# Two-ahead weight sums ahead of the down tiles' low parts on GpSimd, in an eight-core macaron decoder step

**Profiler page.** One profiled execution on the slowest core, in us unless ns is written; L12 is line 12 of the kernel. 1 busy time (PEld: TensorE's weight loads), 2 busy tenths in 40 slices (PEclk: granted clock), 3 DMA queues, 4 the chain that ended last, 5 costly groups with the idle time before them and its releaser, 6 DMA issues.

```text
span 1354.8 us, 21949 instructions; the slowest of 8 cores (1087.0 to 1354.8 us)
## 1 busy us (share of the span) xinstructions
PE 1224.1 (90%) x8532; PEld 1120.7 (83%) x8532; DVE 833.8 (62%) x1362; ACT 482.9 (36%) x834; POOL 569.9 (42%) x425
## 2 busy tenths in 40 slices
PE   4799999999996898899899998699989899999997
PEld 3688888888884887888788888699987788999997
DVE  4756566656668467665665656876623877665443
ACT  3533333333334433434343323232425666502001
POOL 3656566656666586864566644200003333001000
PEclk6799999999998899999999999799999899999999
DMA  5323233333321322232222216566322112698980
GB/s 136 93 80 102 91 102 102 102 96 102 101 93 32 116 86 80 94 93 79 77 94 94 94 60 195 167 188 204 109 90 82 47 63 94 202 325 253 293 265 17
DMA packets 49729, 162.39 MB, mean 120 GB/s; under 512 B 6992, under 2 KB 9424, under 8 KB 49616
## 3 DMA queue, kind: packets, MB, share of 16 engines
q1 hardware_dynamic: 46176, 158.40, 37.7%
q10 hardware_dynamic: 3440, 2.48, 0.6%
HBM read 159.17 MB, written 1.70 MB: 119 GB/s over the span
## 4 chain that ended last, share of the span: by engine, by line
PE 75%; DVE 10%; issue 5%; POOL 4%; ACT 3%; DMA 1%; SPq 0%; DVEq 0%; ACTq 0%; POOLq 0%
PE ps L2605 30%; PE ps L2622 13%; PE ps L3512 8%; PE ps L3055 7%; PE ps L3041 6%; PE ps L3029 5%; PE ps L3641 3%; DVE low L2489 2%; DVE first_x L2697 1%; DMA raw<-in_w_tiles 1%; PE ps L3579 1%; DVE xop_low L2567 1%; POOL wb_low L2996 1%; ACT gh L2682 1%; DVE taps_l L3123 1%
## 5 line engine op out<-in xcount | busy, mean ns | idle before, releaser
L2605 PE MATMUL ps<-xop_high,high 128*128 128x256 f32 x1232 | 355.6, 289 | 37.6 <-DVE low L2489 24.8
L2605 PE MATMUL ps<-xop_low,high 128*128 128x256 f32 x1232 | 353.0, 287 | 0.0
L2605 PE MATMUL ps<-xop_high,low 128*128 128x256 f32 x1232 | 352.9, 286 | 0.0
L2605 PEld LDWEIGHTS ps<-xop_high,high 128*128 128x128 f32 x1232 | 241.0, 196 | 41.6 <-DVE low L2489 22.5
L2605 PEld LDWEIGHTS ps<-xop_low,high 128*128 128x128 f32 x1232 | 241.1, 196 | 1.2 <-issue 0.5
L2605 PEld LDWEIGHTS ps<-xop_high,low 128*128 128x128 f32 x1232 | 240.8, 195 | 0.0
L2489 POOL TENSOR_TENSOR low<-raw,high 128x512 fp32r<-128x512 f32 x88 | 121.7, 1404 | 275.0 <-ACT high L2480 275.0
L2489 DVE TENSOR_TENSOR low<-raw,high 128x512 fp32r<-128x512 f32 x220 | 194.9, 903 | 17.8 <-ACT high L2480 8.2
L2480 ACT CAST high<-raw 128x512 fp32r<-128x512 f32 x308 | 169.2, 618 | 92.9 <-POOL raw L2463 76.8
L2622 PE MATMUL ps<-gh,dhigh 128*128 128x512 f32 x352 | 150.6, 428 | 56.4 <-DVE first_x L2697 26.1
L2622 PE MATMUL ps<-gl,dhigh 128*128 128x512 f32 x352 | 145.0, 412 | 0.0
(11 more groups left out here) (228 smaller groups left out, 2256.6 us busy)
## 6 DMA issues: line engine op xcount, KB each, us to landing
raw<-in_w_tiles SPq DMA_DIRECT2D x86, 512.0 KB, 4.4
draw<-in_w_tiles SPq DMA_DIRECT2D x44, 512.0 KB, 4.8
tail_k<-in_w_tiles SPq DMA_DIRECT2D x40, 512.0 KB, 5.9
wb_raw<-in_w_tiles SPq DMA_DIRECT2D x31, 512.0 KB, 5.0
tail_b<-in_w_tiles SPq DMA_DIRECT2D x30, 512.0 KB, 5.8
wc_raw<-in_w_tiles SPq DMA_DIRECT2D x23, 512.0 KB, 4.5
tail_c<-in_w_tiles SPq DMA_DIRECT2D x20, 512.0 KB, 5.8
wa_raw<-in_w_tiles SPq DMA_DIRECT2D x18, 512.0 KB, 5.2
```

What stands on the lines that cost most here:

```text
L2605: mm = pe.matmul(product_region(J, p), w(J, UNIT_OF[p])[:, rows], x[:, p, kb, :], start=(p in (0, 2, 3) and kb == 0 and k == 0), stop=(kb ...
```

**Old kernel.**

| what | value |
|---|---|
| time, median of 3 runs | 1358.66 us (1354.19 to 1448.63) |
| the profiled execution | 1356.82 us, span of the slowest core (7) 1354.8 us |
| spans of cores 0 to 3, 4 to 7 | 1087.0 to 1098.5 us, 1350.3 to 1354.8 us |
| granted TensorE clock, core 7 | 0.956 of full speed |
| TensorE busy | 1224.1 us (90%) |
| VectorE, ScalarE, GpSimd busy | 833.8 (62%), 482.9 (36%), 569.9 us (42%) |
| TensorE's waits in the first 870 us for `low` (L2489), `u` (L2641), `dlow` (L2502) | 24.8 (longest 15.0), 12.7 (longest 5.0), 10.2 us (longest 6.6) |
| the same for the adds (L2697) | 26.1 us in 21 waits, first set; 19.8 us in 13 waits, second |
| load of a raw half tile, issue to landing | 512 KB, 4.4 us median |

**Task.**

```python
def swiglu_half(x, w_up, w_down):
    gate, up = jnp.split(jnp.einsum('btd,df->btf', x, w_up), 2, axis=-1)
    return jnp.einsum('btf,fd->btd', jax.nn.silu(gate) * up, w_down)

def decoder_layer(x, ...):
    x = layer_norm(ALPHA * x + 0.5 * swiglu_half(x, w_ff1_up, w_ff1_down), ln1_g, ln1_b)
    h = x @ w_in                     # q | k | v | conv_in | gates
    y_a = stick_breaking(q, k_all, v_all) @ w_proj_a
    y_b = conv_module(conv_in) @ w_proj_b
    x = layer_norm(ALPHA * x + (g_a * y_a + g_b * y_b) @ w_out, ln2_g, ln2_b)
    x = layer_norm(ALPHA * x + 0.5 * swiglu_half(x, w_ff2_up, w_ff2_down), ln3_g, ln3_b)
```

**Change tried.** GpSimd's list in a group becomes: the four sums of tile `J + 2`, then the low parts of the down pair `G`, then the low pair of `J + 2`, then sums and low pair of `J + 3`. Before it was: low pair of `J + 1`, down pair, sums and low pair of `J + 2`, sums of `J + 3`. ScalarE rounds a tile one further ahead and in another order (`HIGH_ORDER`), and rounds the down pair at the head of the odd tile. VectorE adds the eight down blocks without weight work between them; that work goes to the up tiles. The token preparation of the second set waits product by product and is spread otherwise over the adds and combines; the norm's centring and scaling of the first set are cut in pieces of two blocks among the combines, and in the near stage the first key tile's low part is made ahead of the second convolution block. The diff, shortened:

```diff
@@ -2407,6 +2407,7 @@
         def late_program():
 
             X_BANK = [0, 3]
+            HIGH_ORDER = (0, 4, 5, 3, 1, 2, 6)
             KEY_BLOCKS = 2 * GROUP // P
 
             def raw_unit(J, pos):
@@ -2481,7 +2482,7 @@
 
             def low_weights(eng, J, p):
 
-                eng.wait_ge(L["w_high"], 7 * J + p + 1)
+                eng.wait_ge(L["w_high"], 7 * J + (HIGH_ORDER.index(p) if J else p) + 1)
                 if p in (0, 1, 4):
                     eng.wait_ge(L["w_sum"], 4 * J + {0: 3, 1: 4, 4: 4}[p])
                 elif p in (3, 5):
...
-            def x_free(eng, t):
+            def x_free(eng, t, p):
                 if t:
-                    eng.wait_ge(L["up_used"], 7 * FT)
+                    eng.wait_ge(L["up_used"], 7 * (FT - 1) + p + 1)
 
...
-            def norm_centre(dve, t, mean):
+            def norm_centre(dve, t, mean, some=range(KB)):
                 if t:
                     dve.wait_ge(L["l_mean"], 2)
                 else:
                     dve.wait_ge(L["l_moved"], 1)
-                for kb in range(KB):
+                for kb in some:
                     dve.wait_ge(L["acc"], KB * (FG * (t + 1) - 1) + kb + 1)
                     dve.tensor_tensor(acc(t)[:, kb, :], acc(t)[:, kb, :], mean, ALU.subtract).then_inc(L["l_cent"], 1)
 
@@ -2758,10 +2760,10 @@
                 act.wait_ge(L["l_cent"], KB * (t + 1))
                 act.activation(lnr[:, :], lns[:, :], ACT.Exp, scale=-0.5).then_inc(L["l_rstd"], 1)
 
-            def norm_scale(dve, t):
+            def norm_scale(dve, t, some=range(KB)):
                 dve.wait_ge(L["l_rstd"], t + 1)
                 dve.wait_ge(L["const_in"], 16 * len(SHARED_CONSTS))
-                for kb in range(KB):
+                for kb in some:
                     dve.wait_ge(L["l_cent"], KB * t + kb + 1)
                     dve.scalar_tensor_tensor(out=acc(t)[:, kb, :], in0=acc(t)[:, kb, :], scalar=lnp[:, 0, kb:kb + 1],
                                              in1=lnr[:, :], op0=ALU.mult, op1=ALU.mult).then_inc(L["l_scaled"], 1)
@@ -2789,38 +2791,67 @@
                             pe.wait_ge(L["acc"], KB * (G + 1))
                             norm_var(pe, 0, 6)
 
-            def group_up_dve(dve, J, follower):
-
-                low_some(dve, follower, (0,))
+            def low_some(dve, J, *products):
+                if J < 2 * FT:
+                    for p in products:
+                        low_weights(dve, J, p)
+
+            def norm_step(dve, G, n):
+                if G == FG + 2:
+                    norm_centre(dve, 0, lnr[:, :], range(2 * n, 2 * n + 2))
+                elif G == FG + 6:
+                    norm_scale(dve, 0, range(2 * n, 2 * n + 2))
+
+            def odd_up_dve(dve, J):
+
+                low_some(dve, J + 1, 0, 1)
                 combine(dve, J, 0)
-                low_some(dve, follower, (1,))
+                low_some(dve, J + 1, 2)
                 combine(dve, J, 1)
-                low_some(dve, follower, (2,))
+                low_some(dve, J + 1, 3)
                 combine(dve, J, 2)
-                low_some(dve, follower, (3, 4))
+                low_some(dve, J + 1, 4)
                 combine(dve, J, 3)
                 hidden(dve, J, 0)
                 combine(dve, J, 4)
                 hidden(dve, J, 1)
                 hidden_low(dve, J)
 
-            def low_some(dve, J, products):
-                if J is not None:
-                    for p in products:
-                        low_weights(dve, J, p)
+            def even_up_dve(dve, J, G):
+
+                combine(dve, J, 0)
+                norm_step(dve, G, 0)
+                combine(dve, J, 1)
+                norm_step(dve, G, 1)
+                combine(dve, J, 2)
+                norm_step(dve, G, 2)
+                low_some(dve, J + 1, 0)
+                combine(dve, J, 3)
+                hidden(dve, J, 0)
+                norm_step(dve, G, 3)
+                low_some(dve, J + 1, 1, 2)
+                combine(dve, J, 4)
+                hidden(dve, J, 1)
+                hidden_low(dve, J)
 
             def high_some(act, J, products):
-                if J is not None:
+                if J < 2 * FT:
                     for p in products:
                         high_weights(act, J, p)
 
-            def group_up_act(act, J, follower, downs=()):
-
-                high_some(act, follower, range(5))
+            def odd_up_act(act, J, G):
+
+                high_down(act, G, 0)
+                high_down(act, G, 1)
                 silu_act(act, J, 0)
-                high_some(act, follower, range(5, 7))
-                for G, k in downs:
-                    high_down(act, G, k)
+                silu_act(act, J, 1)
+                hidden_high(act, J)
+
+            def even_up_act(act, J):
+
+                high_some(act, J + 1, HIGH_ORDER[:5])
+                silu_act(act, J, 0)
+                high_some(act, J + 1, HIGH_ORDER[5:])
                 silu_act(act, J, 1)
                 hidden_high(act, J)
 
@@ -2832,28 +2863,30 @@
                     for c in range(2):
                         tokens_high(act, 0, p, c)
                     high_weights(act, 0, p)
-                group_up_act(act, 0, 1)
+                even_up_act(act, 0)
                 scale_tokens(act, 0)
+                high_some(act, 2, HIGH_ORDER)
                 for t in range(2):
                     for g in range(FG):
                         G, J = FG * t + g, FT * t + 2 * g + 1
-                        group_up_act(act, J, J + 1 if J + 1 < 2 * FT else None, ((G, 0), (G, 1)))
+                        odd_up_act(act, J, G)
                         if 2 * g + 2 < FT:
-                            group_up_act(act, J + 1, None)
-                            high_some(act, J + 2, range(7))
+                            even_up_act(act, J + 1)
+                            high_some(act, J + 3, HIGH_ORDER)
                         elif t == 0:
                             for p in range(7):
                                 for c in range(2):
                                     tokens_high(act, 1, p, c)
-                            group_up_act(act, FT, FT + 1)
+                            even_up_act(act, FT)
                             scale_tokens(act, 1)
+                            high_some(act, FT + 2, HIGH_ORDER)
                         if G == FG + 1:
                             keep_mean(act, 6)
                         elif G == FG + 2:
                             norm_squares(act, 0)
                         elif G == FG + 4:
                             norm_rstd(act, 0, 6)
-                        elif G == FG + 6:
+                        elif G == FG + 7:
                             norm_shift(act)
 
             def forward_dve(dve):
@@ -2872,36 +2905,46 @@
                     elif p == 6:
                         combine(dve, 0, 3)
                 hidden(dve, 0, 0)
-                low_some(dve, 1, (0, 1, 2))
+                low_some(dve, 1, 0, 1, 2)
                 combine(dve, 0, 4)
-                low_some(dve, 1, (3, 4))
+                low_some(dve, 1, 3, 4)
                 hidden(dve, 0, 1)
                 hidden_low(dve, 0)
                 for t in range(2):
                     for g in range(FG):
                         G, J = FG * t + g, FT * t + 2 * g + 1
-                        group_up_dve(dve, J, J + 1 if J + 1 < 2 * FT else None)
+                        odd_up_dve(dve, J)
                         if 2 * g + 2 < FT:
-                            group_up_dve(dve, J + 1, None)
-                            for d, some in enumerate(((0, 1), (), (2,), (), (3,), (), (4,), ())):
-                                low_some(dve, J + 2, some)
+                            even_up_dve(dve, J + 1, G)
+                            for d in range(KB):
                                 add_down(dve, G, d)
+                            low_some(dve, J + 2, 3, 4)
                         elif t == 0:
                             for c in range(2):
                                 tokens_dve(dve, 1, c)
                             for d in range(KB):
-                                if d < 7:
-                                    for c in range(2):
-                                        tokens_low(dve, 1, d, c)
+                                if d < 6:
+                                    tokens_low(dve, 1, d // 2, d % 2)
                                 add_down(dve, G, d)
-                            group_up_dve(dve, FT, FT + 1)
+                            for p in range(3, 7):
+                                for c in range(2):
+                                    tokens_low(dve, 1, p, c)
+                                if p == 4:
+                                    combine(dve, FT, 0)
+                                elif p == 5:
+                                    combine(dve, FT, 1)
+                            combine(dve, FT, 2)
```

(44 more changed lines are left out.)

**Estimate beforehand.** TensorE was taken to bound core 7, with about 31.1 of a group's 33.8 us in matmuls. From 1358 us, 24 + 12 - 9 - 4 - 8 = +15 us gave 1373 us, range 1351 to 1389.

**After the run.** Slower: a run takes 6.8% more time than it did.

The changed kernel took 1449.06 us (1446.6 to 1450.15) beside 1357.14 us for the kernel before in the same runs: a ratio of 1.0683, 95% interval 1.0655 to 1.0711, or some 92 us more. It was forecast at 1373 us, range 1351 to 1389. The slowest core is again one of 4 to 7 (span 1448.2 us); cores 0 to 3 end at 1084.6 to 1093.0 us, some 350 us earlier, so that they do not set the time. The experiments further down ran in two later sets, on chips 12 and 1, and the kernel before took 1372 us in each; so ratios to the kernel before are compared, not times.

What follows compares the result with a forecast made beforehand.

Steps and rivals of the forecast that it cites:

- the first mechanism: GpSimd's new order puts a load ahead of the down pair's low parts, so TensorE waits for them: +24 us.
- the sum: Whole kernel: 24 + 12 - 9 - 4 - 8 = +15 us, from 1358 us.
- the new wait: TensorE, down pair's low parts: some 3.7 us for the 2.5 removed, in each of about 20 groups: +24 us.
- the fallen clock: Down product after the wait: eight matmuls about 0.2 us longer each, 1.6 us, in nearly all groups: roughly +12 us.
- the end of the waits at the adds: Down product: adding the down blocks first removes the wait at the first add and a later one, 2.5 us together.
- the norm's gain: Norm in small pieces: the 5.0 us waits for u and what follows them give back about 9 us.
- The gains at the end: Near stage: 11.64 us hole closes, next key tile waits about 5 us, 8 us back; last down pair rounded earlier, 4 us.

Runs made afterwards that it cites:

- long filling: The changed kernel with 36 small float32 matmul calls put on TensorE before the wait for the down tile's low part: 1509.51 us, ratio 1.0981.
- the short filling: The changed kernel with 18 small float32 matmul calls put on TensorE before the wait for the down tile's low part: 1430.58 us, ratio 1.0407.

**Why the prediction was wrong.**

The direction and the first mechanism were right, the size was not: 15 us forecast, 92 measured. The step that failed is the sum: the new wait and the fallen clock were costed too low, the end of the waits at the adds was taken as given, and the norm's gain did not come.

**The main cause.** GpSimd works its list in order, and the new list puts four sums, which wait for a late load, ahead of the down pair's low parts, whose inputs were ready some 13 us before they were made. This move alone, on the otherwise unchanged kernel, gave a ratio of 1.0422 (1.0362 to 1.0481); with it undone in the changed kernel the ratio fell from 1.0683 to 1.0253. In the changed kernel TensorE waits 113.4 us for those low parts, in 21 groups, where it waited 10.2 us before. The rest of the loss comes from a second cause, told below.

**The size of that wait.** The prediction took 3.7 us a group for the new wait, from a landing 4.4 us or more after the load's issue (4.8 in its sum), four sums of 5.2 us and four low pieces of 5.05 us. Measured in a typical group of the first set of tokens: landing after 5.9 us, sums 5.1 us, pieces 6.28 us, a wait of 6.00 us. Groups of the second set waited 4.1 to 5.2 us. Two terms were mis-sized, each by some 1.2 us. The 4.4 us was a median over all loads of raw half tiles, while this load follows another of 512 KB by 1.4 us; in the trace of the kernel before the very load that the prediction followed had landed 5.4 us after its issue. And the pieces were timed in a stretch where VectorE was mostly at work on PSUM; beside VectorE's low parts a piece takes 1.71 us for 1.26. With two of those low parts moved away the four pieces took 5.42 us, and only the first, beside the low part that was left, took 1.75. The Trainium skill, page "SBUF — State Buffer", section "SBUF: two separate sides", says that a VectorE operation with two SBUF inputs and a GpSimd operation that reads SBUF lock one shared port pair, and that the later one blocks until the first is done. By that rule the pieces are slower beside VectorE's subtractions, and the trace agrees in that: 1.71 us for 1.26. The 0.45 us lost are less than the 0.68 us that such a subtraction takes alone, so whether the block is full stays open here.

The waits for the adds fell by 38.9 us, where the prediction took 2.5 us a group, some 50 us in 20 groups; the group that it read has 2.14 us of idle time. Net of them the new wait cost 64.3 us (103.2 - 38.9) and not 24. Of these, 8.6 us fall in the one group where the sets of tokens change, which waits 15.2 us for 6.6.

**What the prediction took as given.** It said that adding the down blocks first removes the wait at the first add. Alone it does not: the change also moves two low parts of the tile two ahead into VectorE's list ahead of the last combine, where they wait for the same late sums. With GpSimd's order put back alone, TensorE waited 76.9 us for the adds and the ratio was still 1.0253 (1.0198 to 1.0309). With these two low parts also put behind the adds, it waited 30.0 us and the ratio was 0.9903 (0.985 to 0.9957), or 0.999 by the median of all executions. This second cause was missed altogether; in the changed kernel it lies under the first one, and shows as slower low pieces.

**The clock.** The step was right and undersized: 12 us forecast; TensorE is busy 21.7 us longer for the same matmuls. Of the 1056 down matmuls 231 ran slow, for 89 before, each some 0.2 us longer. In the 20 groups that waited 3.5 to 6.0 us the wait was followed by 6 to 14 such matmuls, with no order by its length: 13 after 6.00 us, but also after 3.52, and 14 after 4.23. The kernel before paid too: the same wait of 1.9 to 2.2 us inside the down product was followed by seven or eight slow matmuls in nine groups and by none in eleven. The granted clock of the 14 us after the wait of 6.00 us was 0.79 of 2.4 GHz, a mean over matmuls at the 1.2 and at the 2.4 GHz level; before the wait it was 1.00. With 4.2 us of the wait filled by matmuls whose results are thrown away, the clock of the down product was 1.00 and the group took 36.4 us for 39.2; with all of it filled, 13 of the 1056 down matmuls ran slow. So the idle wait is what makes it fall. Why the same wait of 1.9 us costs in one group and not in the next is open.

**The norm in small pieces** was to give back 9 us and gave nothing. The eight centring operations took a median of 1.64 us, for 0.685 in one block before, as they now run beside GpSimd's sums and low pieces; the first add of their group came 3.65 us late. The two groups with them took 87.8 us for 78 of two ordinary ones, an excess of 10 us where the kernel before had 5. The prediction also put the 5.0 us wait for `u`, the first step of VectorE's combining, to the norm; it stands at the change of the sets of tokens, before the norm's centring, and is 7.3 us in the changed kernel.

**The gains at the end** were forecast as 8 and 4 us. From the first projection to the end the kernel took 517.5 us for 521.2, a gain of 3.7: the hole of 11.64 us before the first key tile closed, but the second key tile then waited 7.8 us and not 5. The last down product took 11.15 us for 12.8 and TensorE was idle 2.88 us before it for 3.64, a gain of 2.4 us.

**The range.** Its upper end, 1389 us, is 16 us above the sum. Here the landing, the disturbed pieces and the clock err the same way and in nearly every group: 1 us more a group is 20 us.

**What to carry to other kernels.**

An engine that works its list in order should first do what is already there: before an item is put ahead, look up when its last input lands, and what work behind it is ready by then. A term that recurs in every group should be costed from the very instruction or load that it stands for, not from a median over all, and with the neighbours it will run beside, not with its duration in a quiet stretch. And where two late items wait side by side, undoing one shows the other: undo them one by one, then both, before a cause is called the whole.

**What the runs showed of the hardware that was not expected.**

- VectorE and GpSimd, each reading two operands from SBUF, slow each other by more than a third: GpSimd's low piece 1.71 us for 1.26, VectorE's centring 1.64 us for 0.685. Beside VectorE's work on PSUM the piece took 1.29 us.
- The second of two 512 KB loads issued 1.4 us apart, here with a third of 256 KB behind it, landed 5.9 us after its issue, where the median of all such loads was 4.2. In nine groups of the kernel before such a load took 4.8 to 6.4 us, median 5.4. Which neighbour makes it late is not shown.
- After an idle wait of TensorE of 3.5 to 6.0 us 6 to 14 matmuls ran at half speed, in no order by the length of the wait; after 1.9 us seven or eight did in nine groups, and none in eleven. Filling 4.2 us of the wait with matmuls whose results are thrown away shortened a group from 39.2 to 36.4 us, and the kernel by 12 to 29 us on one chip.
- One float32 matmul call of 128x128 appears as two matmuls in the trace: 36 calls were 72 matmuls, 8.04 us.
- The same code of the near stage and after took between 514 us (GpSimd's order put back; granted clock 0.98) and 537 us (long filling; 0.92) on the same chip. In one execution of the kernel with the short filling two of cores 4 to 7 ended at 1400.7 and 1407.5 us with a clock of 0.97, the other two at 1455.3 us with 0.91. What sets this is open.
